# Blocks of the next projection moved ahead in every head step, norm gains taken from the weights, output projection begun early (two-layer attention trunk)

### What does this kernel compute?

```python
u = rmsnorm(h, norm_g[0])
q, k, v, iq, ik, iw, z = _split(u @ w_in, A_SPLITS)      # 16 query heads of 128, one k, one v, gates z
sel = top_k(index score of (iq, ik, iw), 128)
p = softmax(rotary(q) * 128 ** -0.5 @ rotary(k) over sel) # causal
h = h + ((p @ v) * silu(z)) @ w_out                       # the output projection
u = rmsnorm(h, norm_g[1]); ...                            # layer two: q, k, v, z of 16 heads, dilated bias
return rmsnorm(h, final_g)
```

### Which lines change?

1. The vector of gains of the norms is no longer a DMA of its own, the first of the sync queue. It lies in unused columns of the first weight tile; VectorE waits for the first half of that tile and copies it out.
2. Three blocks of the next query (or gate) are projected ahead, before the transposes, in each step from 2 to 16, and no longer in step 2 alone.
3. In step 17 three blocks of the first head's output projection (banks 2, 3, 4) stand before the transposes, and two of the second head's (banks 2, 3) behind them, where the last two blocks of the last gate stood. The splits of the first two heads' results into parts (`split_o`) move up into step 16.

```diff
+G_AT = IDX_DIM + IDX_HEADS
+LEAD = 3
+FILL, FILL_BEHIND = ((0, 2), (0, 3), (0, 4)), ((1, 2), (1, 3))
...
-            sp.dma_start(gain[:, :], gains).then_inc(gain_landed, 16)
             load_half(0, one, halves_landed[0])
...
             def out_projection(layer, t):
                 wait_for_head(layer, t)
                 for m in M_ORDER:
+                    if layer == 0 and (t, m) in FILL + FILL_BEHIND:
+                        continue
...
+            def begin_first(blocks):
+                for t, m in blocks:
+                    wait_for_head(0, t)
+                    if t == 0:
+                        pe.wait_ge(scores_read, HEADS * QB)
+                        if m in bank_read:
+                            pe.wait_ge(bank_read[m], BANK[0:N_B].count(m))
+                    out_block(t, m, t == 0, False)
+
             def head_a(hd):
                 query, attend, finish = hd < HEADS + LATE_GATES, 2 <= hd < HEADS + 2, 3 <= hd < HEADS + 3
+                last = hd == HEADS + LATE_GATES - 1
                 if attend:
                     scores(hd - 2, q_hi[:, hd % 2, :], q_lo[:, hd % 2, :], R_Q + hd - 2)
                 if query:
-                    project(G_Q[hd], range(3 if hd == 3 else 0, KT // 2))
+                    project(G_Q[hd], range(LEAD if hd > 2 else 0, KT // 2))
                 if finish:
                     output(hd - 3, v_hi, v_lo)
-
-
-                end = KT - 2 if hd == HEADS + 1 else KT
                 if query:
-                    project(G_Q[hd], range(KT // 2, end))
-                if hd == 2:
-                    project(G_Q[hd + 1], range(0, 3))
+                    project(G_Q[hd], range(KT // 2, KT))
+                if hd >= 2 and query and not last:
+                    project(G_Q[hd + 1], range(0, LEAD))
+                if last:
+                    begin_first(FILL)
                 if attend:
                     turn_probs(hd - 2)
-                if end < KT:
-                    project(G_Q[hd], range(end, KT))
+                if last:
+                    begin_first(FILL_BEHIND)
...
 # ScalarE and VectorE, in their head_a(hd), ahead of the parts of the turned probabilities
+                if hd == HEADS:
+                    split_o(0, 0)
+                    split_o(0, 1)
...
 # VectorE, at the start
-            dve.wait_ge(gain_landed, 16)
+
+            dve.wait_ge(halves_landed[0], 16)
+            dve.tensor_copy(gain[:, :], w_raw[:, 0, G_AT:G_AT + 2 * KT]).then_inc(gain_ready, 1)
+            dve.wait_ge(gain_ready, 1)
             dve.wait_ge(x_landed[0], 16)
```

More of the change, by code:

```diff
@@ L104, in n_of, with build @@
     return g if g < G_OUT[0] else g - HEADS
-def build(nc, xT, x_rows, gains, last_gains, weights, rope_tables, dilated_bias, causal_bias, ident_in, out):
+def build(nc, xT, x_rows, last_gains, weights, rope_tables, dilated_bias, causal_bias, ident_in, out):
     with ExitStack() as ctx:
@@ L203, in build @@
         first_hi_ready, ones_r_ready, diag_hi_ready = sem("first_hi_ready"), sem("ones_r_ready"), sem("diag_hi_ready")
-        gain_landed, causal_landed, bias_landed = sem("gain_landed"), sem("causal_landed"), sem("bias_landed")
+        gain_ready, causal_landed, bias_landed = sem("gain_ready"), sem("causal_landed"), sem("bias_landed")
         ident_landed, table_landed = sem("ident_landed"), sem("table_landed")
@@ L885, in _ @@
             split_half(0, one, halves_landed[0])
-            act.wait_ge(gain_landed, 16)
+            act.wait_ge(gain_ready, 1)
             act.wait_ge(first_hi_ready, 1)
@@ L943, in _ @@
             act.preload_act_table(ACT.Exp)
-            for hd in range(2, HEADS + 2):
+            for hd in range(2, HEADS + 3):
                 head_a(hd)
-            split_o(0, 0)
-            head_a(HEADS + 2)
-            split_o(0, 1)
             out_projections(0)
@@ L1388, in _ @@
             dve.wait_ge(bias_landed, 16)
-            for hd in range(2, HEADS + 2):
+            for hd in range(2, HEADS + 3):
                 head_a(hd)
-            split_o(0, 0)
-            head_a(HEADS + 2)
-            for t in range(1, HEADS):
+            for t in range(2, HEADS):
                 split_o(0, t)
@@ L1602 @@
     weights[G_OUT[1]:G_OUT[1] + HEADS] = np.asarray(inputs["b_w_out"])[0].reshape(HEADS, P, D_MODEL)
-    gains = np.asarray(inputs["norm_g"]).reshape(2, KT, P).transpose(2, 0, 1).reshape(P, 2 * KT)
+    weights[G_IK][:, G_AT:G_AT + 2 * KT] = np.asarray(inputs["norm_g"]).reshape(2, KT, P).transpose(2, 0, 1).reshape(
+        P, 2 * KT)
     last_gains = np.broadcast_to(np.asarray(inputs["final_g"]).reshape(1, 2, SEQ), (P, 2, SEQ))
@@ L1607 @@
     arrays = {
-        "x_turned": x.T, "x_rows": x.reshape(QB, P, 2, SEQ), "gains": gains, "last_gains": last_gains,
+        "x_turned": x.T, "x_rows": x.reshape(QB, P, 2, SEQ), "last_gains": last_gains,
         "weights": weights,
```

### Where does the old version spend its time?

The page is one execution under the profiler, slowest core; times in us unless marked ns, Lnnn a source line. Parts: engine busy times, 40 slices in busy tenths (PEclk is TensorE's granted clock), DMA queues, the critical chain, the costliest instruction groups (busy, mean ns, idle before and its releaser), DMA issues.

```text
span 926.8 us, 13197 instructions
## 1 busy us (share of the span) xinstructions
PE 917.7 (99%) x4763; PEld 794.7 (86%) x4763; DVE 629.0 (68%) x1395; ACT 426.5 (46%) x775; POOL 550.8 (59%) x413
## 2 busy tenths in 40 slices
PE   9999999999999999999999999999999999999997
PEld 8898888788888888888888898989898898988886
DVE  6898898677667641138868686878878686875213
ACT  6665323455455543254343445343443445454335
POOL 2776544555555544457666776677666677674544
PEclk9999999999999999999999999999999999999999
DMA  8332332111111123221222212222222222222412
GB/s 326 128 101 77 116 111 91 46 46 51 64 46 46 50 87 114 92 91 60 101 91 92 82 64 83 92 82 78 69 91 91 92 72 68 89 92 69 137 68 91
DMA packets 24257, 82.00 MB, mean 88 GB/s; under 512 B 2816, under 2 KB 3072, under 8 KB 24192
## 3 DMA queue, kind: packets, MB, share of 16 engines
q1 hardware_dynamic: 23904, 80.63, 26.0%
q10 hardware_dynamic: 288, 0.52, 0.2%
HBM read 79.04 MB, written 2.10 MB: 88 GB/s over the span
## 4 chain that ended last, share of the span: by engine, by line
PE 96%; DVE 2%; POOL 1%; issue 0%; ACT 0%; DVEq 0%; ACTq 0%; POOLq 0%
PE ps L351 17%; PE ps L353 17%; PE ps L352 17%; PE ps L386 3%; PE ps L385 3%; PE ps L384 3%; PE ps L497 3%; PE ps L496 3%; PE ps L495 3%; PE ps L487 3%; PE ps L486 3%; PE ps L485 3%; PE ps L449 2%; PE ps L436 2%; PE ps L437 2%; PE ps L438 2%
## 5 line engine op out<-in xcount | busy, mean ns | idle before, releaser
L1419 POOL TENSOR_TENSOR w_lo<-w_raw,w_hi 128x1024 fp32r<-128x1024 f32 x136 | 328.9, 2425 | 176.7 <-ACT w_hi L687 176.1
L351 PE MATMUL ps<-u_hi,w_hi 128*128 128x512 f32 (+1 forms) x712 | 275.5, 387 | 0.3 <-POOL w_lo L1419 0.2
L353 PE MATMUL ps<-u_hi,w_lo 128*128 128x512 f32 (+1 forms) x712 | 274.5, 386 | 0.0
L352 PE MATMUL ps<-u_lo,w_hi 128*128 128x512 f32 (+1 forms) x712 | 274.5, 386 | 0.0
L351 PEld LDWEIGHTS ps<-u_hi,w_hi 128*128 128x128 f32 x712 | 133.8, 188 | 26.3 <-DVE u_lo L1032 0.6
L353 PEld LDWEIGHTS ps<-u_hi,w_lo 128*128 128x128 f32 x712 | 133.6, 188 | 25.8
L352 PEld LDWEIGHTS ps<-u_lo,w_hi 128*128 128x128 f32 x712 | 133.7, 188 | 25.4
L687 ACT ACTIVATE w_hi<-w_raw 128x1024 fp32r<-128x1024 f32 x136 | 141.5, 1053 | 24.9 <-DMA w_raw<-weights 15.0
L1211 DVE STREAM_TRANSPOSE bias_a<-neg_s 32x320 f32<-32x320 f32 x240 | 120.7, 503 | 25.1 <-POOL neg_s L1466 22.1
L795 ACT ACTIVATE probs<-neg_s,neg_max 128x128 f32<-128x128 f32 (+3 forms) x128 | 70.5, 552 | 51.5 <-DVE neg_max L1193 51.4
L1476 POOL TENSOR_TENSOR pT_lo<-bias_a,pT_hi 128x896 fp32r<-128x896 f32 (+1 forms) x30 | 46.6, 1573 | 70.4 <-ACT pT_hi L809 70.4
(11 more groups left out here) (218 smaller groups left out, 1732.0 us busy)
## 6 DMA issues: line engine op xcount, KB each, us to landing
w_raw<-weights SPq DMA_DIRECT2D x136, 512.0 KB, 3.3
gated<-x_rows SPq DMA_DIRECT2D x4, 512.0 KB, 8.4
h<-x_turned SPq DMA_DIRECT2D x7, 256.0 KB, 6.1
out<-gated SPq DMA_DIRECT2D x6, 256.0 KB, 2.0
w_raw<-weights SPq DMA_DIRECT2D x4, 256.0 KB, 4.9
table<-rope_tables SPq DMA_DIRECT2D x2, 512.0 KB, 7.4
neg_s<-weights SPq DMA_DIRECT2D x1, 512.0 KB, 7.1
table<-last_gains SPq DMA_DIRECT2D x1, 512.0 KB, 4.1
```

The lines of the kernel that those rows point to most:

```text
L351: pe.matmul(out, w_hi[:, g % SLOTS, blk], u_hi[:, k, tokens], start=(at == 0), stop=False)
L352: pe.matmul(out, w_hi[:, g % SLOTS, blk], u_lo[:, k, tokens], start=False, stop=False)
L353: last = pe.matmul(out, w_lo[:, g % SLOTS, blk], u_hi[:, k, tokens], start=False, stop=(at == KT - 1))
L1419: pool.tensor_tensor(w_lo[:, g % SLOTS, :], w_raw[:, g % 2, :], w_hi[:, g % SLOTS, :].bitcast(F32), ALU.subtract).then_inc(w_lo_ready, 1)
```

### How fast was the old version?

| | |
|---|---|
| time, median of 3 | 928.43 us (928.43 to 928.98) |
| profiled execution | 928.65 us, its span 926.8 us |
| TensorE (PE) | busy 917.7 us, 99% of the span |
| VectorE (DVE), ScalarE (ACT), GpSimd (POOL) | busy 629.0, 426.5, 550.8 us |
| chain that ended last | PE 96%, DVE 2%, POOL 1% |
| PE in 175 to 190 us | busy 13.36 of 15 us, granted clock 1.00 |
| PE in 190 to 300, 300 to 326, 326 to 332, 332 to 400 us | busy the whole of each stretch |
| idle of PE in the waits | L449 for POOL L1456: 1.6 us, once; L624 for DVE L1294: 1.1 us; L413 for POOL L1448: 0.4 us |

### What was expected?

The prediction took TensorE, busy 99% of the span, to bound the kernel where the change acts. It summed 2.2 + 0.35 = 2.55 us off 928.43, giving 925.9 us, between 925.1 and 927.2.

### Faster or slower?

Run time stayed within half a per cent, down by 0.17%.

| | before | after |
|---|---|---|
| median | 928.59 us (22 runs) | 927.16 us (22 runs, 925.98 to 927.76) |
| ratio after / before | | 0.9983, 95% interval 0.9977 to 0.9989 |
| span of the profiled execution | 926.8 us | 925.1 us |
| PE busy in 175 to 190 us | 13.36 of 15 us | 15.00 of 15 us |
| PE busy in 300 to 326 us | 26.00 of 26 us | 25.45 of 26 us |

The kernel is 1.43 us faster by the medians, which is 0.15%, and 0.17% by the ratio of the table; 2.55 us (0.27%) were forecast. The last two rows of the table say where to look: the gap of step 3 is closed, and a new one of 0.55 us is open just before 317.4 us, in step 16.

A forecast was written before the change was run, and what follows sets the result against it.

The forecast's parts named there:

- the gap of step 3: Before step 3's transposes, in the step with only five blocks: three blocks put into TensorE's idle time gain 2.2 us.
- the start: At the kernel's beginning: without the gains' DMA ahead of them, the first weights land some 0.4 us sooner; 0.35 us counted.
- The gain of step 3 "isn't given back": Steps after 3: each has eight blocks as before and step 17 has ten, so the 2.2 us stay gained.
- Beginning that projection early fills nothing by itself: Step 17: starting the output projection early gains nothing of its own, since TensorE's stretch there was already full.
- The strongest way to the other side: 13 later steps: the next bank, asked for three blocks earlier, comes late; 0.3 us lost each, 3.9 us back, time 929.8.

### Why was the prediction right in its main term and missed what the change does to the other engines?

A step is one turn of the pipeline over the heads, 10.3 us long; a block is three matmuls of 128x512, 0.68 us of TensorE.

- **Main cause.** The kernel is 1.43 us faster (928.59 to 927.16 us). In the two profiled executions, 1.7 us apart, the blocks moved ahead closed TensorE's gap in step 3 and brought 2.08 us, a collision of VectorE and GpSimd in step 16 took 0.94 us back, and 0.64 us come from the start.
- **The gap of step 3, forecast 2.2 us: right.** TensorE idled there because the step had five blocks and the probabilities came too late. Filled with three blocks, that step and the next, in which TensorE had had to fill up again, gained 2.08 us in the two profiles (from 0.64 us ahead at 29 us to 2.72 us ahead in step 4). The PSUM bank that the three blocks need was free in time: TensorE never waited for it, and the steps up to 15 kept 10.3 us.
- **The gain of step 3 "isn't given back": the step that failed.** The prediction counted TensorE's blocks in each later step, and put at nothing what the change moves on the other engines. In step 16 VectorE now ran two subtractions of 128x512 with both inputs in SBUF beside GpSimd's scaling of the probabilities. The scaling took 3.01 us instead of 2.06, the transposes waited for it, and that step and the next were 0.94 us longer together (10.83 and 10.71 us against twice 10.3). This is the main cause of the shortfall: with the two subtractions made by GpSimd in its own idle time, the scaling was back at 2.07 us, the wait was gone, and the kernel took 926.10 us instead of 927.16, near the 925.9 that was forecast. The runs of the two kernels overlap (925.04 to 927.11 and 925.98 to 927.76 us), but their profiles, alike at the start within 0.01 us, are 0.84 us apart where the output projection proper begins.
- **It could be read beforehand.** The trace of the kernel before has the same two engines delaying each other behind the heads, where TensorE didn't wait for it. A subtraction of this kind that takes 0.69 us elsewhere took 2.48 us beside GpSimd's weight split:

```profile
338.07 5.22 POOL L1419 TENSOR_TENSOR w_lo<-w_raw,w_hi 128x1024 fp32r<-128x1024 f32 x2 [2.54 <-ACT w_hi L687]
338.54 2.48 DVE L1248 TENSOR_TENSOR o_lo<-gated,o_hi 128x512 fp32r<-128x512 f32 x1 [0.78 <-ACT o_hi L819]
```

- **Why these subtractions and not VectorE work in general.** Two spare subtractions of that kind, added in eleven other steps, stretched the scaling to 3.01 us there too, lengthened each step from 10.30 to 11.06 us and the kernel by 8.7 us (927.95 to 936.62). Two spare transposes with one input, in the same place and of nearly the same length, left the step at 10.30 us. The step's chain from one set of transposes through masks, rotation and scaling to the next is near TensorE's own 10.3 us, so of the 0.95 us added to the scaling 0.76 show in the step.
- **"Beginning that projection early fills nothing by itself": misleading.** The prediction also counted on five blocks of the output projection in step 17 to keep the gain, and that was right. With the blocks moved ahead but no output projection begun early, TensorE waited 1.6 us in step 17 and the kernel took 927.75 us, 1.65 more than with them and with no collision (926.10). Blocks that each step passes to the one before are missing from the last step in the end, so the five blocks are part of the gain and not an extra. What they do without the moved blocks was not run. The forecast sum was not hurt, because the change had both.
- **The start, forecast 0.35 us from weights that land sooner: uncertain in size, and its path only half right.** With the gains' DMA gone the first half tile's split began at 4.33 us instead of 5.00. But the lead that reaches the heads goes with when the last of four loads of rows lands for the roots of the first norm: in all eight profiles these are copied 4.5 to 4.6 us after the last square begins, between 28.61 and 29.48 us with the change and at 29.31 without. Alone on the kernel before, the change of the gains gave 928.11 against 928.61 us, interval of the ratio 0.9984 to 1.0002, which is not clear of nothing.
- **The strongest way to the other side**, every later step losing 0.3 us because its bank comes free too late, did not come: no wait for a bank appears.
- **Range and chances.** 927.16 lies inside 925.1 to 927.2, just under its upper end. That it does, by 0.04 us, is partly luck: the range was not drawn with a loss of 0.94 us in mind. The most likely outcome had been called faster by over 0.2% (0.74); it is 0.17% by the ratio, because of the collision.

### What carries over to other kernels?

Where one engine is full and its only gap is early in a pipeline, moving work a stage ahead all along can pay, but in this kernel only because the last stage got work from behind it; write down which work that is. When a change moves an instruction of VectorE with two inputs in SBUF, look at what GpSimd runs at that moment, even if neither is on the critical path. In these runs one of the two was delayed each time (the scaling by 0.95 us, or the subtraction by 2.2), and moving the pair of subtractions once more only chose another victim. In a stage whose side chain is nearly as long as the bound engine's work, the delayed neighbour may do the small operation itself in its idle time, as GpSimd did here in 1.3 us each.

### What did the runs show of the hardware?

- VectorE's 1.44 us of subtractions with two SBUF inputs stretched four GpSimd multiplications of 2.06 us in sum to 3.01 us; 1.37 us of VectorE transposes with one input left them at 2.07 us. The stretch is in the recorded duration of the instruction, here of the second of the four (1.54 us instead of 0.59), and not in a row of idle time of GpSimd.
- The one that starts later waits: a VectorE subtraction that started beside a GpSimd subtraction already under way ended 0.55 us behind its end, recorded with 2.885 us instead of 0.69. The GpSimd subtraction had itself started 0.22 us behind a first one of VectorE and took 2.71 us instead of 2.41. The Trainium skill, page "SBUF — State Buffer", section "SBUF: two separate sides", calls this an exclusive lock held for the whole instruction; those rows agree. Its section "Who interferes with whom" says that a VectorE instruction with at most one SBUF input, outside the modes that use two ports, doesn't contend with GpSimd; the scaling of 2.07 us beside the transposes agrees.
